# Dilated attention's scores from stacked 128-row operands, two matmuls in place of three

## The chip, the cores and the metric

The kernel runs on one core of a Trainium2 chip. The metric is the device time of one execution in microseconds (us), a median over runs. The core's engines are TensorE (PE; its weight loads are listed apart as PEld), VectorE (DVE), ScalarE (ACT), GpSimd (POOL) and SyncE (SP), which issues the DMAs. Each engine works through its own list of instructions in order, and semaphores hold an instruction until others have been done.

## What is computed

One decoder layer on 512 tokens of width 1024: a half-step gated feed-forward network (FFN), a mixing layer, and a second half-step FFN. The mixing layer projects its normalised input once, runs stick-breaking attention (8 heads) and dilated window attention (12 query heads in three groups, 4 key/value heads), and merges both by gates. The part that the change touches is the dilated scores:

```python
for g, (window, dil) in enumerate(DIL_GROUPS):      # 3 groups
    m = jnp.arange(window // dil + 1)
    idx = t_pos[:, None] - dil * m[None, :]
    ...
    sc = jnp.einsum('bhqd,bhqmd->bhqm', qblk[g], kg).astype(jnp.float32) * scale
    ...
    p = e / den
```

Queries and keys are rotated (rope) before it. A head has 64 channels.

## The kernel before

**Split products.** Every float32 operand of a matmul is kept as two parts: `hi`, rounded to the engine's fp32r format by a ScalarE copy, and `lo`, the rest, `x - hi`, by a VectorE subtraction. A product is three matmuls into one PSUM accumulator: hi by hi, hi by lo, lo by hi (`product`, lines 1207 to 1210).

**Units.** The projections are done in units of 128 output columns: 24 matmuls of 128x512, in two halves of 12 (`Ua`, `Ub`), or, for an output projection of the stick-breaking part, 12 at once (`Us`). Weights come by DMA into a ring of four buffers `w_raw`; ScalarE makes `w_hi` (line 487) and VectorE `w_lo` (line 785) two units ahead of TensorE, and a buffer is loaded anew once its `w_lo` is done.

**The list of steps.** `mix_schedule` writes one list, `MIX_STEPS`, for the mixing layer, and ScalarE, VectorE and TensorE each walk it, doing their part of each step. SyncE has its own loop over the units. The steps that matter here:

- `fin` finishes a projected unit. For a rotated query (`rq`, six of them, head pairs 0 and 1 times three groups) or key (`rk`, two of them) VectorE makes `roped` (line 1074), ScalarE writes `dq_hi` or `dk_hi` (line 681), VectorE `dq_lo` or `dk_lo` (line 1079). One unit holds two heads, on rows (partitions) 0 to 63 and 64 to 127. A dilated head is called j, from 0 to 3, and `a` is j modulo 2.
- `dscores (j, r)`, 16 of them (4 heads, 4 residues): TensorE makes the scores of 128 queries against 512 keys (group 0) and twice against 128 (groups 1, 2), on the head's 64 rows, three matmuls each. VectorE then adds the mask and takes the maximum (line 1138), ScalarE the exponential (line 724).
- `dadd`: VectorE adds the three groups' weights (line 1154), ScalarE scales (line 730). `dturn`: TensorE transposes (line 1453), ScalarE writes `pT_hi` (line 738); `dlo`: VectorE writes `pT_lo` (line 1162). `dpv`: the product with the values (lines 1216, 1218).
- `scores`, `suffix`, `pv`: the same for stick-breaking attention; a head's `pv` needs VectorE's `spA_lo` (line 1109) and `sv` (line 1083).

In the list, two or three halves of units stand between the steps of one dilated block. The finishes of the key and queries of head pair 1 lie among the first dilated blocks; those of pair 0 lie among the stick-breaking steps.

**Memory.** The buffers of pair 0 of the dilated operands overlap the far end of `gsb_tiles`, where the gates are kept, so some gate steps on VectorE wait for `pv_done`.

Of the kernel before, what the change touches and what calls it, by code (L numbers as in the profile page):

```python
# [41 lines left out]
NG = 3  # L42
# [137 lines left out]


ROPES = [u for u in FINS if mix_kind(u)[0] in ("rq", "rk")]

# [4 lines left out]
def build(nc, A, out):  # L188
# [3 lines left out]
    with ctx:  # L192
# [55 lines left out]
        with ExitStack() as mix:  # L248
# [5 lines left out]
            with ExitStack() as att:  # L254
                raw = sb("raw", [P, 2, SEQ], F32, att)
                with ExitStack() as s:
                    spA_hi = sb("spA_hi", [P, 1280], F32R, s)
                    spA_lo = sb("spA_lo", [P, 1280], F32R, s)
                    ebuf = sb("ebuf", [P, 1280], F32, s)

                    sv = sb("sv", [P, 2, BLK, 2 * P], F32R, s)
                    sq_hi = sb("sq_hi", [P, 2, SEQ], F32R, s)
                    sq_lo = sb("sq_lo", [P, 2, SEQ], F32R, s)
                    sk_hi = sb("sk_hi", [P, 2, SEQ], F32R, s)
                    sk_lo = sb("sk_lo", [P, 2, SEQ], F32R, s)
# [3 lines left out]
                dq_hi = [None, None]  # L269
                dq_lo, dk_hi, dk_lo, dv = ([None, None] for _ in range(4))  # L270

                def dl_buffers(jp, where):
                    dq_hi[jp] = sb(f"dq_hi{jp}", [P, NG, SEQ], F32R, where)
                    dq_lo[jp] = sb(f"dq_lo{jp}", [P, NG, SEQ], F32R, where)
                    dk_hi[jp] = sb(f"dk_hi{jp}", [P, SEQ], F32R, where)
                    dk_lo[jp] = sb(f"dk_lo{jp}", [P, SEQ], F32R, where)
# [4 lines left out]
                unused = sb("unused", [P, 4616], F32, att)  # L281
                gsb_tiles = sb("gsb_tiles", [P, KD, SEQ], F32, att)
# [64 lines left out]
        op_hi_done = sem("op_hi_done")  # L347
        op_lo_done = sem("op_lo_done")
        z_done = sem("z_done")
        soft_step = sem("soft_step")  # L350
# [35 lines left out]
        def head_rows(h):  # L386
            return slice(HD * (h % 2), HD * (h % 2) + HD)

        def v_parts(t):
# [34 lines left out]
        def _(sp):  # L424
# [32 lines left out]
            ffn(FFN_A, A["w13a"], A["w2a"], True)  # L457
            for u in range(MIX, GATE):
                load(u, 0, A["wmix"][u - MIX])
            for u in range(GATE, END):  # L460
                c, n = GATE_COLS[(u - GATE) % 2]
                load(u, 0, A["wgate"][(u - GATE) // 2, :, c:c + n])
            for u in range(END, WO):
# [17 lines left out]
        def _(act):  # L481
# [153 lines left out]
            for kind, w in MIX_STEPS:  # L635
# [23 lines left out]
                elif kind == "fin":  # L659
# [6 lines left out]
                    elif what in ("rq", "rk"):  # L666
                        act.wait_ge(rope_step, 2 * (ROPES.index(w) + 1))
                        dst = dq_hi[pair][:, g, :] if what == "rq" else dk_hi[pair][:]
                        src = roped[:]
# [109 lines left out]
        def _(dve):  # L779
# [205 lines left out]
            def take_out(w):  # L985

                what, pair, g = mix_kind(w)
                if w - 2 >= MIX:
                    dve.wait_ge(op_lo_done, w - 2 - MIX + 1)
                dve.wait_ge(unit_done, w + 1)  # L990
# [39 lines left out]
            for kind, w in MIX_STEPS:  # L1030
# [9 lines left out]
                elif kind == "gate":  # L1040
                    dve.wait_ge(unit_done, w + 1)
                    if w >= END - 4:
                        dve.wait_ge(pv_done, 2 * SB_PAIRS + 2)
# [11 lines left out]
                elif kind == "fin":  # L1055
# [4 lines left out]
                    if what in "qk":  # L1060
                        hi, lo = (sq_hi, sq_lo) if what == "q" else (sk_hi, sk_lo)
                        dve.wait_ge(op_hi_done, fin)
                        dve.tensor_tensor(lo[:, pair % 2, :], src, hi[:, pair % 2, :].bitcast(F32),
                                          ALU.subtract).then_inc(op_lo_done, 1)
                    elif what in ("rq", "rk"):
# [4 lines left out]
                        if t:  # L1070
                            dve.wait_ge(op_lo_done, n)
# [3 lines left out]
                        hi = dq_hi[pair][:, g, :] if what == "rq" else dk_hi[pair][:]  # L1075
                        lo = dq_lo[pair][:, g, :] if what == "rq" else dk_lo[pair][:]
                        dve.wait_ge(rope_step, 2 * t + 2)
                        dve.wait_ge(op_hi_done, fin)
                        dve.tensor_tensor(lo, roped[:], hi.bitcast(F32), ALU.subtract).then_inc(op_lo_done, 1)
                    else:  # L1080
                        hi, lo = v_parts(sv[:, pair % 2, :, :] if what == "v" else dv[pair][:])
                        dve.wait_ge(op_hi_done, fin)
                        dve.tensor_tensor(lo,
# [122 lines left out]
        def _(pe):  # L1206
# [14 lines left out]
            def bank_free(u0, i):  # L1221
# [12 lines left out]
                else:  # L1234
                    pe.wait_ge(op_lo_done, last - MIX + 1)

# [127 lines left out]
            for kind, w in MIX_STEPS:  # L1364
# [18 lines left out]
                elif kind == "scores":  # L1383
                    hp, a = w // 2, w % 2
                    rows = slice(HD * a, HD * a + HD)
                    pe.wait_ge(op_lo_done, through(("q", hp, 0), ("k", hp, 0)))
                    if w == 0:
# [30 lines left out]
                elif kind == "pv":  # L1418
                    hp = w // 2
                    pe.wait_ge(op_lo_done, through(("v", hp, 0)))  # L1420
                    pe.wait_ge(a_split, 3 * w + 3)
# [8 lines left out]
                elif kind == "dscores":  # L1430
# [3 lines left out]
                    own = slice(r * P, (r + 1) * P)  # L1434
                    pe.wait_ge(op_lo_done, through(("rq", jp, NG - 1), ("rk", jp, 0)))
# [19 lines left out]
                elif kind == "dpv":  # L1455
                    jp = w // 2
                    pe.wait_ge(op_lo_done, through(("rv", jp, 0)))
                    pe.wait_ge(pt_split, DIL * (w + 1))
# [105 lines left out]
```

## Time and profile before

| | |
|---|---|
| median of 3 runs | 1127.63 us (1126.98 to 1127.87) |
| profiled execution, its own time | 1127.22 us |
| profiled execution, its span | 1125.3 us |
| TensorE busy | 1101.4 us, 98% |
| VectorE busy | 770.2 us, 68% |
| ScalarE busy | 543.7 us, 48% |
| granted TensorE clock, mean | 0.997 |

The span runs from the first to the last instruction; the execution's own time holds 1.9 us more around it. Times below are us from the start of the span. The mixing layer lies at about 400 to 660 us, the dilated scores at 525.2 to 648.3 us. Busy TensorE time counts pipelined matmuls, so starts of consecutive instructions say more than durations do.

### The profile page before, as it was taken

The page shows a single profiled execution, that of the slowest core. Times are in us where ns is not written, and L with a number is a line of the kernel's source. Part 1 is how long each engine was busy: PE and PEld are TensorE (multiplying, and loading weights), DVE is VectorE, ACT ScalarE, POOL GpSimd, SP SyncE. Part 2 cuts the span into 40 slices and gives each one's busy share as a digit, 9 for nine tenths or more (in the row PEclk, how much of TensorE's full clock was granted, in tenths as well). Part 3 has the DMA queues.
Part 4 walks back from the last instruction along what each step waited for, and adds up shares of the span by engine and source line. Part 5 has one row for each costly group of instructions (what it writes and reads, how often), then busy time and mean ns, then how long its engine had stood idle before and what let it go on. Part 6 is the DMA issues. An engine that isn't in the chain of part 4 may idle for free.

```text
span 1125.3 us, 15594 instructions
## 1 busy us (share of the span) xinstructions
PE 1101.4 (98%) x6033; PEld 943.5 (84%) x6033; DVE 770.2 (68%) x1090; ACT 543.7 (48%) x870; POOL 2.7 (0%) x6
## 2 busy tenths in 40 slices
PE   8999999999999999999999999999999999999996
PEld 6888899988998788877777778788898899889985
DVE  7876378745868778678765556667774578637864
ACT  6554155523644456567755543425552355415642
POOL 0000000000000000000000000000000000000000
PEclk9999999999999999999999999999999999999999
DMA  8323233332324212111112113422233323333222
GB/s 295 96 75 113 75 113 113 113 94 94 93 73 131 79 39 75 56 38 53 51 57 75 52 57 96 142 94 94 90 104 106 95 94 113 94 94 113 82 68 75
DMA packets 34295, 103.18 MB, mean 92 GB/s; under 512 B 4144, under 2 KB 7472, under 8 KB 34224
## 3 DMA queue, kind: packets, MB, share of 16 engines
q1 hardware_dynamic: 34224, 102.21, 28.9%
q8 instruction: 47, 0.77, 0.3%
q14 instruction: 24, 0.20, 0.1%
HBM read 100.10 MB, written 2.10 MB: 91 GB/s over the span
## 4 chain that ended last, share of the span: by engine, by line
PE 85%; DVE 6%; ACT 4%; issue 3%; SPq 1%; DMA 1%; POOL 0%; POOLq 0%; DVEq 0%; ACTq 0%
PE acc_pair L1208 24%; PE acc_pair L1209 24%; PE acc_pair L1210 24%; PE pair_bank L1208 2%; PE pair_bank L1210 2%; PE pair_bank L1209 2%; DVE w_lo L785 1%; PE bank L1208 1%; PE bank L1210 1%; PE bank L1209 1%; ACT rope L646 1%; ACT w_hi L487 1%; DMA w_raw<-in_w13a 1%; PE bank L1216 1%; PE bank L1218 1%
## 5 line engine op out<-in xcount | busy, mean ns | idle before, releaser
L1208 PE MATMUL acc_pair<-xg_hi,w_hi 128*128 128x512 f32 (+1 forms) x693 | 265.5, 383 | 1.5 <-DVE w_lo L1016 1.5
L1209 PE MATMUL acc_pair<-xg_lo,w_hi 128*128 128x512 f32 (+1 forms) x693 | 259.8, 375 | 0.0
L1210 PE MATMUL acc_pair<-xg_hi,w_lo 128*128 128x512 f32 (+1 forms) x693 | 259.1, 374 | 0.0
L487 ACT ACTIVATE w_hi<-w_raw 128x1024 fp32r<-128x1024 f32 (+3 forms) x159 | 154.3, 976 | 147.9 <-PE acc_pair L1210 147.3
L785 DVE TENSOR_TENSOR w_lo<-w_raw,w_hi 128x1024 fp32r<-128x1024 f32 (+3 forms) x159 | 178.6, 1126 | 42.3 <-ACT w_hi L487 41.3
L1210 PEld LDWEIGHTS acc_pair<-xg_hi,w_lo 128*128 128x128 f32 x693 | 130.5, 188 | 24.6
L1208 PEld LDWEIGHTS acc_pair<-xg_hi,w_hi 128*128 128x128 f32 x693 | 130.8, 189 | 23.1 <-issue 2.8
L1209 PEld LDWEIGHTS acc_pair<-xg_lo,w_hi 128*128 128x128 f32 x693 | 131.0, 189 | 19.9 <-issue 0.7
L1210 PE MATMUL acc_pair<-hid_hi,w_lo 128*128 128x512 f32 x352 | 138.8, 394 | 0.0
L1209 PE MATMUL acc_pair<-hid_lo,w_hi 128*128 128x512 f32 x352 | 138.2, 393 | 0.0
L1208 PE MATMUL acc_pair<-hid_hi,w_hi 128*128 128x512 f32 x352 | 136.9, 389 | 0.0
L956 DVE SCALAR_TENSOR_TENSOR x<-acc_pair,x 128x512 f32<-128x512 f32 x56 | 38.7, 691 | 113.7 <-PE acc_pair L1210 113.6
L1209 PEld LDWEIGHTS acc_pair<-hid_lo,w_hi 128*128 128x128 f32 x352 | 66.1, 188 | 15.1
L1208 PEld LDWEIGHTS acc_pair<-hid_hi,w_hi 128*128 128x128 f32 x352 | 66.1, 188 | 14.4
L1210 PEld LDWEIGHTS acc_pair<-hid_hi,w_lo 128*128 128x128 f32 x352 | 66.2, 188 | 13.4
L519 ACT ACTIVATE s_hi<-s_raw 128x1536 fp32r<-128x1536 f32 x35 | 52.1, 1488 | 47.7 <-DVE s_raw L857 47.7
L872 DVE TENSOR_TENSOR s_lo<-s_raw,s_hi 128x1536 fp32r<-128x1536 f32 x35 | 61.5, 1758 | 13.7 <-ACT s_hi L519 13.7
L884 DVE TENSOR_TENSOR acc_pair<-acc_pair,ysum 128x512 f32<-128x512 f32 x35 | 24.5, 700 | 56.1 <-PE acc_pair L1210 56.1
L1208 PE MATMUL acc_pair<-t_hi,s_hi 128*128 128x256 f32 x210 | 59.5, 283 | 2.6 <-ACT acc_pair L571 2.6
L1210 PE MATMUL acc_pair<-t_hi,s_lo 128*128 128x256 f32 x210 | 59.4, 283 | 0.0
L1209 PE MATMUL acc_pair<-t_lo,s_hi 128*128 128x256 f32 x210 | 59.3, 282 | 0.0
L534 ACT ACTIVATE gate<-gate 128x512 f32<-128x512 f32 x44 | 27.6, 627 | 50.0 <-DVE gate L886 50.0
(220 smaller groups left out, 2059.7 us busy)
## 6 DMA issues: line engine op xcount, KB each, us to landing
w_raw<-in_w13b SPq DMA_DIRECT2D x44, 512.0 KB, 3.6
w_raw<-in_w13a SPq DMA_DIRECT2D x40, 512.0 KB, 3.8
w_raw<-in_wmix SPq DMA_DIRECT2D x22, 512.0 KB, 3.5
w_raw<-in_w2a SPq DMA_DIRECT2D x16, 512.0 KB, 3.6
w_raw<-in_w2b SPq DMA_DIRECT2D x16, 512.0 KB, 3.5
w_raw<-in_wgate SPq DMA_DIRECT2D x8, 512.0 KB, 3.5
w_raw<-in_wend SPq DMA_DIRECT2D x8, 512.0 KB, 3.5
w_raw<-in_wo SPq DMA_DIRECT2D x8, 512.0 KB, 3.5
```

The lines of the kernel that those rows point to most:

```text
L487: act.activation(w_hi[:, s, 0:width], w_raw[:, s, 0:width], ACT.Copy).then_inc(whi_done, 1)
L519: act.activation(s_hi[:, g % 2], s_raw[:], ACT.Copy).then_inc(s_hi_done, 1)
L534: act.activation(gate[:, f % 2, :], gate[:, f % 2, :], ACT.Silu).then_inc(silu_done, 1)
L646: act.activation(rope2[to:to + HD // 2, t % 2, :].rearrange("c (r p) -> c r p", r=DIL), acc[w % RING][c:c + HD // 2, :].rearrange("c (p r) ...
L785: dve.tensor_tensor(w_lo[:, s, 0:width], w_raw[:, s, 0:width], w_hi[:, s, 0:width].bitcast(F32), ALU.subtract).then_inc(wlo_done, 1)
L872: dve.tensor_tensor(s_lo[:, g % 2], s_raw[:], s_hi[:, g % 2].bitcast(F32), ALU.subtract).then_inc(s_lo_done, 1)
L884: dve.tensor_tensor(late, late, p5, ALU.add).then_inc(p5_added, 1)
L956: dve.scalar_tensor_tensor(x[:, m, :], acc[s][:], scale, x[:, m, :], ALU.mult, ALU.add).then_inc(acc_read[s], 1)
L1208: pe.matmul(o, w_h, r_h, start=first, stop=False, skip_group_check=check)
L1209: pe.matmul(o, w_h, r_l, start=False, stop=False, skip_group_check=check)
L1210: return pe.matmul(o, w_l, r_h, start=False, stop=last, skip_group_check=check)
L1216: pe.matmul(bank[3][:, col:SEQ], v[:, P * a:P * (a + 1)], a_h, start=first, stop=False, skip_group_check=True)
```

## The change

The three matmuls of a scores product become two that use all 128 rows. For head a, a stacked query `dq2[:, a, g]` holds the hi part on the head's own 64 rows and the lo part on the other 64; a stacked key `dk2[:, a]` holds the key's hi part on both halves; and `dk_lo[:, a]` holds the lo part on the head's rows and zeros on the others. Then `dq2` by `dk2` gives hi by hi plus lo by hi, and `dq2` by `dk_lo` gives hi by lo. The same three terms are summed.

- ScalarE writes each head's hi part by an instruction of its own on 64 rows, and VectorE each head's lo part: two instructions of 64x512 in place of one of 128x512, in each of the eight finishes. For queries VectorE writes the lo part to the other head's rows.
- SyncE copies the key's hi part from one half of the rows to the other by two DMAs (64 rows of 2 KB) for each pair. It waits for ScalarE's hi parts of the key first, and stands in SyncE's order ahead of the load of the unit seven after the key's.
- GpSimd writes the zeros, two memsets of 64x512 for each pair, the second pair's after `pv_done` has counted all eight stick-breaking heads.
- A scores step waits for two more semaphores. The count of finished parts is now `split_parts(n)`, since a rotated unit has two.
- The buffers are larger by 1024 words a partition and pair, and the overlap with `gsb_tiles` reaches further: one gate step (unit `GATE + 6`) waits for `pv_done` 10, in place of the last two gate steps.

```diff
+def split_parts(n):
+    return sum(2 if what in ("rq", "rk") else 1 for what, _, _ in MIX_ORDER[:n])
+KEYS = [u for u in FINS if mix_kind(u)[0] == "rk"]
...
+                    dq2[jp] = sb(f"dq2_{jp}", [P, 2, NG, SEQ], F32R, where)
+                    dk2[jp] = sb(f"dk2_{jp}", [P, 2, SEQ], F32R, where)
+                    dk_lo[jp] = sb(f"dk_lo{jp}", [P, 2, SEQ], F32R, where)
...
+        def stacked(w, head):
+            what, pair, g = mix_kind(w)
+            return dq2[pair][:, head, g, :] if what == "rq" else dk2[pair][:, head, :]
...
+            for u in range(MIX, END):
+                if u - 7 in KEYS:
+                    sp.wait_ge(op_hi_done, split_parts(u - 7 - MIX + 1))
+                    for head in (0, 1):
+                        key = stacked(u - 7, head).bitcast(F32)
+                        sp.dma_start(key[head_rows(head + 1), :], key[head_rows(head), :]).then_inc(twin_done, 16)
...
-                    act.activation(dst, src, ACT.Copy).then_inc(op_hi_done, 1)
+                    if what in ("rq", "rk"):
+                        for head in (0, 1):
+                            rows = head_rows(head)
+                            act.activation(stacked(w, head)[rows, :], src[rows, :], ACT.Copy).then_inc(op_hi_done, 1)
+                    else:
+                        act.activation(dst, src, ACT.Copy).then_inc(op_hi_done, 1)
...
+            pool.wait_ge(unit_done, chunk_base(FFN_A, len(CHUNKS) - 1) + 2 * CHUNKS[-1][1])
+            for jp in range(DL_PAIRS):
+                if jp:
+                    pool.wait_ge(pv_done, 2 * SB_PAIRS)
+                for head in (0, 1):
+                    pool.memset(dk_lo[jp][head_rows(head + 1), head, :].bitcast(F32), 0.0).then_inc(zeros_done, 1)
...
-                    if w >= END - 4:
+                    if w == GATE + 6:
                         dve.wait_ge(pv_done, 2 * SB_PAIRS + 2)
...
-                        dve.wait_ge(op_hi_done, fin)
-                        dve.tensor_tensor(lo, roped[:], hi.bitcast(F32), ALU.subtract).then_inc(op_lo_done, 1)
+                        dve.wait_ge(op_hi_done, split_parts(fin))
+                        for head in (0, 1):
+                            rows, hi = head_rows(head), stacked(w, head)
+                            lo = hi[head_rows(head + 1), :] if what == "rq" else dk_lo[pair][rows, head, :]
+                            dve.tensor_tensor(lo, roped[rows, :], hi[rows, :].bitcast(F32),
+                                              ALU.subtract).then_inc(op_lo_done, 1)
...
+                    pe.wait_ge(twin_done, 32 * (KEYS.index(MIX + MIX_ORDER.index(("rk", jp, 0))) + 1))
+                    pe.wait_ge(zeros_done, 2 * (jp + 1))
...
-                    product(bank[0], dq_hi[jp][rows, 0, own], dq_lo[jp][rows, 0, own], dk_hi[jp][rows, :],
-                            dk_lo[jp][rows, :], True, False, True)
-                    for g in (1, 2):
-                        mm = product(bank[1][:, (g - 1) * P:g * P], dq_hi[jp][rows, g, own], dq_lo[jp][rows, g, own],
-                                     dk_hi[jp][rows, own], dk_lo[jp][rows, own], g == 1, g == 2, True)
+                    for g in range(NG):
+                        o = bank[1][:, (g - 1) * P:g * P] if g else bank[0]
+                        keys = own if g else slice(0, SEQ)
+                        pe.matmul(o, dq2[jp][:, a, g, own], dk2[jp][:, a, keys], start=g < 2, stop=False,
+                                  skip_group_check=True)
+                        mm = pe.matmul(o, dq2[jp][:, a, g, own], dk_lo[jp][:, a, keys], start=False, stop=g != 1,
+                                       skip_group_check=True)
```

TensorE's instructions at the first scores step, before (line, operation, output<-operands, size; the sizes are printed as 128 though the operands there have 64 rows):

```order
L1210 MATMUL acc_pair<-xg_hi,w_lo 128x512
L1208 MATMUL pair_bank<-dk_hi,dq_hi 128x512
L1209 MATMUL pair_bank<-dk_lo,dq_hi 128x512
L1210 MATMUL pair_bank<-dk_hi,dq_lo 128x512
L1208 MATMUL pair_bank<-dk_hi,dq_hi 128x128
L1209 MATMUL pair_bank<-dk_lo,dq_hi 128x128
L1210 MATMUL pair_bank<-dk_hi,dq_lo 128x128
L1208 MATMUL pair_bank<-dk_hi,dq_hi 128x128
L1209 MATMUL pair_bank<-dk_lo,dq_hi 128x128
L1210 MATMUL pair_bank<-dk_hi,dq_lo 128x128
L1216 MATMUL bank<-spA_hi,sv 128x512
```

The same place in the changed kernel (`dk_0` and `dq_0` are `dk2` and `dq2` of pair 0):

```order
L1241 MATMUL acc_pair<-xg_hi,w_lo 128x512
L1477 MATMUL pair_bank<-dk_0,dq_0 128x512
L1479 MATMUL pair_bank<-dk_lo,dq_0 128x512
L1477 MATMUL pair_bank<-dk_0,dq_0 128x128
L1479 MATMUL pair_bank<-dk_lo,dq_0 128x128
L1477 MATMUL pair_bank<-dk_0,dq_0 128x128
L1479 MATMUL pair_bank<-dk_lo,dq_0 128x128
L1247 MATMUL bank<-spA_hi,sv 128x512
```

Three of nine matmuls are gone, one of 512 columns and two of 128; what stands ahead and behind is the same.

VectorE's instructions round a finish among the first dilated blocks (a query of pair 1), before:

```order
L1141 TENSOR_SCALAR stats<-stats 128x1
L996 TENSOR_TENSOR raw<-acc_pair,cos 128x512
L1069 TENSOR_TENSOR rope<-rope,sin 128x512
L1074 TENSOR_TENSOR roped<-raw,rope 128x512
L1079 TENSOR_TENSOR dq_lo<-roped,dq_hi 128x512
L1162 TENSOR_TENSOR pT_lo<-bank,pT_hi 128x4x128
L785 TENSOR_TENSOR w_lo<-w_raw,w_hi 128x512
L1150 RECIPROCAL stats<-stats 128x1
L1154 TENSOR_TENSOR prob<-prob 128x128 x2
```

and the same place now:

```order
L1172 TENSOR_SCALAR stats<-stats 128x1
L1025 TENSOR_TENSOR raw<-acc_pair,cos 128x512
L1098 TENSOR_TENSOR rope<-rope,sin 128x512
L1103 TENSOR_TENSOR roped<-raw,rope 128x512
L1109 TENSOR_TENSOR dq_1<-roped,dq_1 64x512 x2
L1193 TENSOR_TENSOR pT_lo<-bank,pT_hi 128x4x128
L814 TENSOR_TENSOR w_lo<-w_raw,w_hi 128x512
L1181 RECIPROCAL stats<-stats 128x1
L1185 TENSOR_TENSOR prob<-prob 128x128 x2
```

The subtraction is two instructions of 64 rows, and `pT_lo` and the `w_lo` of a coming unit stand behind both.

## Rows read from the trace of the kernel before

**Rows 1.** What TensorE waited for from 400 to 700 us (line, releaser, total, times, longest).
```profile
PE bank L1453 <- ACT prob L730: 2.4, 2, 1.6
PE pair_bank L1415 <- DVE spA_lo L1099: 1.4, 1, 1.4
PE bank L1216 <- DVE sv L1083: 0.5, 1, 0.5
```

**Rows 2.** Busy time of each engine in 500 to 524 us.
```profile
500.00:524.00 24.00, 21.99 (x120) 17.91 (x119) 22.39 (x39) 17.63 (x30) 0.00 (x0) 1.00 0.17 55
```

**Rows 3.** Timeline of TensorE, the first scores step (start us, duration us).
```profile
524.84 0.39 PE L1210 MATMUL acc_pair<-xg_hi,w_lo 128*128 128x512 f32 x1
525.16 0.50 PE L1208 MATMUL pair_bank<-dk_hi,dq_hi 64*128 64x512 f32 x1
...
525.96 0.22 PE L1208 MATMUL pair_bank<-dk_hi,dq_hi 64*128 64x128 f32 x1
526.02 0.27 PE L1209 MATMUL pair_bank<-dk_lo,dq_hi 64*128 64x128 f32 x1
...
526.47 0.27 PE L1210 MATMUL pair_bank<-dk_hi,dq_lo 64*128 64x128 f32 x1
526.67 0.51 PE L1216 MATMUL bank<-spA_hi,sv 128*128 128x512 f32 x1
527.01 0.40 PE L1218 MATMUL bank<-spA_lo,sv 128*64 128x512 f32 x1
```

**Rows 4.** The same view, streams with all 128 rows on both sides.
```profile
522.27 0.45 PE L1208 MATMUL acc_pair<-xg_hi,w_hi 128*128 128x512 f32 x1
522.55 0.39 PE L1209 MATMUL acc_pair<-xg_lo,w_hi 128*128 128x512 f32 x1
...
569.00 0.39 PE L1210 MATMUL acc_pair<-xg_hi,w_lo 128*128 128x512 f32 x1
569.23 0.39 PE L1216 MATMUL bank<-pT_hi,dv 128*128 128x512 f32 x1
```

**Rows 5.** Line 714: ScalarE on 64 rows, min/median/max ns of eight.
```profile
L714 ACT ACTIVATE ys_hi<-ysum x8: 619/628/632, 411.0 to 541.1; 64x512 fp32r<-64x512 f32 x8
```

**Rows 6.** Timeline of ScalarE, VectorE and TensorE round one finish of a rotated query.
```profile
548.38 0.63 ACT L681 ACTIVATE dq_hi<-roped 128x512 fp32r<-128x512 f32 x1
549.04 0.60 ACT L738 ACTIVATE pT_hi<-bank 128x512 fp32r<-128x512 f32 x1
549.53 1.05 ACT L487 ACTIVATE w_hi<-w_raw 128x1024 fp32r<-128x1024 f32 x1
...
549.12 0.69 DVE L1079 TENSOR_TENSOR dq_lo<-roped,dq_hi 128x512 fp32r<-128x512 f32 x1 [2.21 <-ACT dq_hi L681]
549.73 0.68 DVE L1162 TENSOR_TENSOR pT_lo<-bank,pT_hi 128x512 fp32r<-128x512 f32 x1
550.62 1.22 DVE L785 TENSOR_TENSOR w_lo<-w_raw,w_hi 128x1024 fp32r<-128x1024 f32 x1 [0.21 <-ACT w_hi L487]
...
553.24 0.66 PE L1453 MATMUL bank<-identf,prob 128*128 128x128 f32 x4 [0.78 <-ACT prob L730]
```

**Rows 7.** Timeline of VectorE and TensorE, a value step in stick-breaking attention.
```profile
475.15 0.69 DVE L1109 TENSOR_TENSOR spA_lo<-ebuf,spA_hi 128x512 fp32r<-128x512 f32 x1
475.87 0.69 DVE L1120 TENSOR_TENSOR ys_lo<-ysum,ys_hi 64x512 fp32r<-64x512 f32 x1
...
475.96 0.48 PE L1216 MATMUL bank<-spA_hi,sv 128*128 128x512 f32 x1
```

**Rows 8.** Timeline of ScalarE and TensorE, two late blocks: scaling and the transposes after it.
```profile
575.79 0.72 ACT L730 ACTIVATE prob<-prob,stats 128x512 f32<-128x512 f32 x1 [2.34 <-DVE prob L1154]
...
578.78 0.60 PE L1453 MATMUL bank<-identf,prob 128*128 128x128 f32 x4
...
649.95 0.72 ACT L730 ACTIVATE prob<-prob,stats 128x512 f32<-128x512 f32 x1 [2.57 <-DVE prob L1154]
...
651.33 0.60 PE L1453 MATMUL bank<-identf,prob 128*128 128x128 f32 x4
```

More of the change, by code:

```diff
@@ L268, in build @@
                 prob = sb("prob", [P, 2, 6 * P], F32, att)
-                dq_hi = [None, None]
-                dq_lo, dk_hi, dk_lo, dv = ([None, None] for _ in range(4))
+                dq2, dk2, dk_lo, dv = ([None, None] for _ in range(4))
                 def dl_buffers(jp, where):
[L273 to L276, printed above, removed]
                     dv[jp] = sb(f"dv{jp}", [P, DIL, 2 * P], F32R, where)
+                    dq2[jp] = sb(f"dq2_{jp}", [P, 2, NG, SEQ], F32R, where)
+                    dk2[jp] = sb(f"dk2_{jp}", [P, 2, SEQ], F32R, where)
+                    dk_lo[jp] = sb(f"dk_lo{jp}", [P, 2, SEQ], F32R, where)
                 dl_buffers(1, att)
@@ L348, in build @@
         op_lo_done = sem("op_lo_done")
+        twin_done = sem("twin_done")
+        zeros_done = sem("zeros_done")
         z_done = sem("z_done")
@@ L457, in _ @@
             ffn(FFN_A, A["w13a"], A["w2a"], True)
[L458 to L462, printed above, removed]
+            for u in range(MIX, END):
[4 more added lines that the diff above has]
+                        sp.dma_start(key[head_rows(head + 1), :], key[head_rows(head), :]).then_inc(twin_done, 16)
+                if u < GATE:
+                    load(u, 0, A["wmix"][u - MIX])
+                else:
+                    c, n = GATE_COLS[(u - GATE) % 2]
+                    load(u, 0, A["wgate"][(u - GATE) // 2, :, c:c + n])
             for u in range(END, WO):
@@ L667, in _ @@
                         act.wait_ge(rope_step, 2 * (ROPES.index(w) + 1))
-                        dst = dq_hi[pair][:, g, :] if what == "rq" else dk_hi[pair][:]
                         src = roped[:]
@@ L680, in _ @@
                         act.wait_ge(pv_done, 2 * SB_PAIRS)
-                    act.activation(dst, src, ACT.Copy).then_inc(op_hi_done, 1)
+                    if what in ("rq", "rk"):
+                        for head in (0, 1):
+                            rows = head_rows(head)
+                            act.activation(stacked(w, head)[rows, :], src[rows, :], ACT.Copy).then_inc(op_hi_done, 1)
+                    else:
+                        act.activation(dst, src, ACT.Copy).then_inc(op_hi_done, 1)
                 elif kind == "scores":
@@ L1074, in _ @@
                         dve.tensor_tensor(roped[:], src, turn, ALU.add).then_inc(rope_step, 1)
-                        hi = dq_hi[pair][:, g, :] if what == "rq" else dk_hi[pair][:]
-                        lo = dq_lo[pair][:, g, :] if what == "rq" else dk_lo[pair][:]
                         dve.wait_ge(rope_step, 2 * t + 2)
-                        dve.wait_ge(op_hi_done, fin)
-                        dve.tensor_tensor(lo, roped[:], hi.bitcast(F32), ALU.subtract).then_inc(op_lo_done, 1)
+                        dve.wait_ge(op_hi_done, split_parts(fin))
+                        for head in (0, 1):
[3 more added lines that the diff above has]
+                                              ALU.subtract).then_inc(op_lo_done, 1)
                     else:
                         hi, lo = v_parts(sv[:, pair % 2, :, :] if what == "v" else dv[pair][:])
-                        dve.wait_ge(op_hi_done, fin)
+                        dve.wait_ge(op_hi_done, split_parts(fin))
                         dve.tensor_tensor(lo,
@@ L1234, in bank_free @@
                 else:
-                    pe.wait_ge(op_lo_done, last - MIX + 1)
+                    pe.wait_ge(op_lo_done, split_parts(last - MIX + 1))
             def unit(u0, i, rhs, ks, before=None, half=None):
@@ L1385, in _ @@
                     rows = slice(HD * a, HD * a + HD)
-                    pe.wait_ge(op_lo_done, through(("q", hp, 0), ("k", hp, 0)))
+                    pe.wait_ge(op_lo_done, split_parts(through(("q", hp, 0), ("k", hp, 0))))
                     if w == 0:
@@ L1419, in _ @@
                     hp = w // 2
-                    pe.wait_ge(op_lo_done, through(("v", hp, 0)))
+                    pe.wait_ge(op_lo_done, split_parts(through(("v", hp, 0))))
                     pe.wait_ge(a_split, 3 * w + 3)
@@ L1434, in _ @@
                     own = slice(r * P, (r + 1) * P)
-                    pe.wait_ge(op_lo_done, through(("rq", jp, NG - 1), ("rk", jp, 0)))
+                    pe.wait_ge(op_lo_done, split_parts(through(("rq", jp, NG - 1), ("rk", jp, 0))))
+                    pe.wait_ge(twin_done, 32 * (KEYS.index(MIX + MIX_ORDER.index(("rk", jp, 0))) + 1))
+                    pe.wait_ge(zeros_done, 2 * (jp + 1))
+                    a = j % 2
                     if n:
@@ L1456, in _ @@
                     jp = w // 2
-                    pe.wait_ge(op_lo_done, through(("rv", jp, 0)))
+                    pe.wait_ge(op_lo_done, split_parts(through(("rv", jp, 0))))
                     pe.wait_ge(pt_split, DIL * (w + 1))
```

6 lines of the change are left out of this document (3 added, 3 removed).

## The prediction

> **What bounds the kernel now.** I read the page's busy shares first: TensorE is busy 98% of the span at the full clock, so outside its few waits whatever it issues is paid. Next, TensorE's waits in the mixing layer [rows 1]: 2.4 us for ScalarE's scaling of `prob` (twice, longest 1.6), 1.4 us for VectorE's `spA_lo`, 0.5 us for VectorE's `sv`. The reader is to see that these are the only places where another engine leads, and that all three chains run through VectorE or ScalarE. Then the busy time of 500 to 524 us [rows 2]: VectorE 22.39 of 24 us, more than TensorE's 21.99. So two regimes take turns: VectorE and ScalarE lead from late in stick-breaking attention through the first dilated blocks (to about 561 us), and TensorE leads after that. The change takes work from TensorE and gives work to the other two; each part counts only where its engine leads.
>
> **What a scores step costs TensorE.** I go by starts [rows 3]. From the last matmul of the unit ahead (524.84) to the second of the stream behind (527.01) are 2.17 us. Two ordinary steps of 512 columns lie in that, 0.23 each (569.00 to 569.23, [rows 4]), so the nine matmuls cost 2.17 - 0.46 = 1.71 us. More than their columns ask: the three of 512 columns take 525.16 to 525.96, 0.80 instead of 0.69, entry takes 0.32 instead of 0.23, the way out 526.47 to 526.67 (0.20 instead of 0.11), and the first of the next stream 0.34 instead of 0.23. Each time the stream changes between 64-row and 128-row operands, some 0.2 us is lost. Between two 128-row streams with different operands there is nothing of the kind (569.00 to 569.23), except 0.05 after 128-column matmuls (522.27 to 522.55 is 0.28) [rows 4].
>
> Now six matmuls on 128 rows: 0.23 + 0.23 for the long ones, 0.06 for the next (525.96 to 526.02), three at 0.11 (526.02 to 526.47 is four steps, 0.45), and the 0.05: together 0.91 us. A step saves 1.71 - 0.91 = 0.80 us. Bounds: if the 0.2 us of each switch had another cause and stayed, only the three matmuls' own steps go, 0.23 + 0.11 + 0.11 = 0.45 us; above it nothing, since all four surcharges are counted.
>
> The Trainium skill's page "TensorE: Matmul & The Clock Gate", section "Back-to-back issue gap", gives N/2.4 + 2.5 ns for a matmul of N columns at the full clock and no price for a change of rows. By it a step saves 0.33 us (768 columns and three matmuls), 11 steps 3.6 us, and the sum below would end at 1129.7. The trace's steps (0.23 for 512 columns, but 0.11 for 128) and its surcharges speak against it.
>
> **What a finish costs ScalarE and VectorE.** Half the rows don't halve the time: ScalarE takes 0.63 us for 64x512 [rows 5] and as much for 128x512 (548.38, [rows 6]); VectorE 0.69 for 64x512 (475.87, [rows 7]) and for 128x512 (549.12, [rows 6]). Back to back, starts are nearer: on ScalarE 0.66 and 0.49 (548.38, 549.04, 549.53), I take 0.55; on VectorE 0.61 (549.12 to 549.73). VectorE's halves wait for both of ScalarE's. So the full price in a chain through both is 0.55 + 0.61 = 1.16 us. Where `w_lo` comes next VectorE had 0.28 us of room ahead of it (549.73 + 0.61 = 550.34, start 550.62), which leaves 0.88.
>
> **Where the eight finishes lie.**
> - `rk` of pair 0 (431 us): VectorE has some room before the value step that needs it. Estimate: 0.2.
> - `rq` group 0 (469 us): VectorE goes on without a pause over `w_lo` to `spA_lo`, which ends at 475.84; TensorE's value step starts at 475.96 [rows 7]. Room 0.12 us, so the 0.88 becomes a wait.
> - `rq` group 1 (479 us): ScalarE's exponentials follow it and VectorE waits for these, so only ScalarE's 0.55 counts. It lasts to the suffix step at 502 us, where TensorE already waits 1.4 us for `spA_lo` [rows 1].
> - `rq` group 2 (507 us): VectorE is full [rows 2] and TensorE waits for its `sv` [rows 1]: 1.16.
> - `rk` of pair 1 and `rq` groups 0 and 1 of pair 1 (539, 548, 557 us): these are in the loop that makes the transposes wait for ScalarE (0.78 at 553.24, [rows 6]; 2.4 in all, [rows 1]). 0.88 + 0.88, and 1.16 for the last, where the coming `w_lo` is of half size and had no room ahead: 2.9.
> - `rq` group 2 of pair 1 (564 us): two more halves of units and the first product with the values lie ahead of the transposes; nothing.
>
> Sum: 0.2 + 0.88 + 0.55 + 1.16 + 2.9 = 5.7 us later at 561 us.
>
> **What TensorE gets back.** The first five scores steps (525 to 557 us) lie where the chain leads: their 0.80 us become longer waits at the transposes. From the sixth on TensorE leads. The chain has room there: scaling ends at 575.79 + 0.72 = 576.51, the transposes start at 578.78, 2.3 us later; the tightest is 650.67 against 651.33, 0.66 [rows 8]. This is less than 0.80, so the last two blocks lose some 0.3 us. Gain: 11 x 0.80 - 0.3 = 8.5 us.
>
> **At no cost.** The key DMAs and SyncE's wait: behind it stand the loads of units 13 and 24, held until the key's hi part is out, but used only some units later (a unit is 24 steps of 0.23, 5.5 us); without that cover a load's landing would show. The copied keys are needed many units later too. The memsets: the second pair run at about 530 us, while VectorE waits for ScalarE; GpSimd does nothing else there. If each took half a microsecond out of VectorE in the loop, 1 us. The new waits of a scores step are met long before; the moved gate wait is on a product that TensorE issues ahead of the very unit that the gate step needs, so it adds nothing.
>
> **Sum.** 5.7 - 8.5 = -2.8 us. The profiled execution took 1127.22 us, so 1124.4; the median of the runs is 0.4 above it: **1124.8 us**, 0.25% less. A measurement of this kernel tells about 0.2%, 2.3 us, from no change.
>
> **Rivals.**
> - **The surcharge stays.** Only the 0.45 us of the removed matmuls are saved: 11 x 0.45 = 5.0, less 5.7, so 0.7 us slower, 1128.3. For it: switches coincide with new operands and banks. Against: the product with the values after a unit has these too and no surcharge [rows 4]. By the page's rule above this case ends at 1129.7; I give it no chance of its own beyond the 15%, since the trace's steps of 0.11 us are not the page's.
> - **The halves cost the full 1.16 at all eight finishes**, the room beside them being my reading of a single pattern: 9.3 - 8.5 = 0.8 us slower, 1128.4. 13%.
> - **Slower: the chain keeps the lead after 561 us.** Mechanism: TensorE's period in a dilated block falls by 0.80 us, and the loop mask, exponential, addition, scaling, with the weight splits between, sets the pace, so that scores steps pay nothing. With none of 11 paid: 5.7 us slower, 1133.3. It decides against the kernel by more than 2.3 us once fewer than (5.7 - 2.3) / 0.80 = 4 steps pay. Against: 2.3 us of room in an ordinary block [rows 8]. 10%.
> - **The finishes are mostly absorbed**, because the loop has waits that I have taken for work: half the price, 2.8 - 8.5 = 5.7 us faster, 1121.9. 12%.
> - My forecast: 50%, of which a fifth ends within 0.2%, since its 2.8 us stand close to that bound; its own range 1123.2 to 1126.
>
> **How the numbers follow.** Faster: 0.40 + 0.12 = 0.52. Slower: 0.10, and 0.01 for the dear end of the second rival. The rest 0.37. The range reaches from the absorbed case, 1121.8, past the two small losses to 1129.8; what it leaves out is chiefly the slower rival.
>
> **What would show it.** In the changed kernel's trace: starts from the unit's last matmul to the second of the next stream 1.37 us apart instead of 2.17, with no 0.34 step; TensorE waiting some 0.8 us for `spA_lo` near 476 us; its waits for ScalarE's scaling rising from 2.4 us in two to some 8 us in four or so, all before 570 us; halves of 0.63 and 0.69 us; no wait for `twin_done` or `zeros_done`. I am wrong if a scores step still takes over 1.2 us, if TensorE reaches 561 us less than 3 or more than 8 us late, or if transposes wait in the late blocks.

## The result

The changed kernel takes 1130.04 us (median of 22 runs, 1126.93 to 1133.69) against 1127.4 us (22 runs, 1125.61 to 1129.52) before: ratio 1.0027, 95% interval 1.0017 to 1.0036. It is slower by 0.27%, where 0.25% faster was forecast. The profiled execution took 1129.77 us, 2.55 more than that of before (1127.22).

TensorE is busy 6.5 us less than before (1101.4), as it should be with 48 matmuls fewer, and yet the span is 2.7 us longer. From the page of the changed kernel, its span and its busy times:

```profile
span 1128.0 us, 15537 instructions
...
PE 1094.9 (97%) x5985; PEld 941.3 (83%) x5985; DVE 774.3 (69%) x1098; ACT 549.1 (49%) x878; POOL 4.8 (0%) x10
```

So the time went into TensorE standing still, or into slower work. What TensorE waits for from 400 to 700 us, in the view of [rows 1]:

```profile
PE bank L1489 <- ACT prob L753: 8.7, 4, 3.7
...
PE bank L1247 <- DVE sv L1114: 1.9, 1, 1.9
PE pair_bank L1446 <- DVE spA_lo L1130: 1.6, 1, 1.6
```

The scaling waits went from 2.4 us in two to 8.7 in four: the prediction said some 8 in four or so. The wait for `sv` is the first surprise: 0.5 us before, 1.9 now. The second surprise stands in no list of waits. Busy time by stretches (columns as in [rows 2]: stretch, its length, busy time with the number of instructions of TensorE, its loads, VectorE, ScalarE and GpSimd, then the granted clock):

```profile
515.00:520.00 5.00, 3.13 (x13) 1.98 (x12) 4.68 (x6) 4.81 (x10) 0.00 (x0) 0.67 0.29 72
520.00:525.00 5.00, 5.00 (x19) 4.11 (x19) 3.89 (x9) 0.63 (x1) 0.00 (x0) 0.65 0.08 33
...
550.00:555.00 5.00, 3.55 (x12) 3.02 (x13) 3.57 (x9) 3.88 (x7) 0.00 (x0) 0.66 0.25 75
...
570.00:575.00 5.00, 4.39 (x15) 3.57 (x16) 3.42 (x7) 3.28 (x6) 0.00 (x0) 0.66 0.16 52
```

The next view is the same of the kernel before, where nothing in these places is below full clock:

```profile
520.00:525.00 5.00, 5.00 (x31) 4.30 (x29) 4.93 (x9) 4.09 (x7) 0.00 (x0) 1.00 0.16 52
...
550.00:555.00 5.00, 4.22 (x21) 3.23 (x20) 4.59 (x11) 2.75 (x5) 0.00 (x0) 1.00 0.31 105
...
570.00:575.00 5.00, 5.00 (x25) 3.75 (x24) 2.52 (x5) 2.70 (x6) 0.00 (x0) 1.00 0.02 3
```

A granted clock of 0.66 over 5 us is 2 x 0.34 x 5 = 3.4 us at 1.2 GHz, the rest at 2.4 GHz. Before, the 520 to 525 stretch had 31 matmuls; now TensorE is busy all through it and gets 19 done. Three low stretches, one of 6.8 us (the first two rows) and two of 3.4, 13.6 us together, lie in the changed kernel's mixing layer and none in that of before. The timeline of TensorE beside the first:

```profile
518.33 0.79 PE L1247 MATMUL bank<-spA_hi,sv 128*128 128x512 f32 x1 [1.87 <-DVE sv L1114]
518.93 0.63 PE L1249 MATMUL bank<-spA_lo,sv 128*64 128x512 f32 x1
519.35 0.52 PE L1247 MATMUL bank<-spA_hi,sv 128*128 128x384 f32 x1
```

Behind the wait of 1.87 us, the step from the second 512-column matmul to the next is 0.42 us; at full clock it is 0.23 [rows 4]. The other two stand beside waits for the scaling:

```profile
540.64 0.66 PE L1489 MATMUL bank<-identf,prob 128*128 128x128 f32 x4 [1.21 <-ACT prob L753]
551.45 1.12 PE L1489 MATMUL bank<-identf,prob 128*128 128x128 f32 x4 [3.73 <-ACT prob L753]
561.29 0.66 PE L1489 MATMUL bank<-identf,prob 128*128 128x128 f32 x4 [1.49 <-ACT prob L753]
570.61 0.66 PE L1489 MATMUL bank<-identf,prob 128*128 128x128 f32 x4 [2.24 <-ACT prob L753]
581.41 0.60 PE L1489 MATMUL bank<-identf,prob 128*128 128x128 f32 x4
...
659.97 0.66 PE L1489 MATMUL bank<-identf,prob 128*128 128x128 f32 x4
```

Read in windows of 0.2 us, the granted clock falls at 516.7 us, 0.2 us into the wait of 1.87; at 550.8, 3.1 us into the wait of 3.73; and at 571.3, 0.7 us after the wait of 2.24. Beside the waits of 1.21 and 1.49 us it stays up. So the falls lie at the long waits, but the length of a wait doesn't set them: the first comes when its wait has hardly begun. The Trainium skill's page "TensorE: Matmul & The Clock Gate", section "What's actually happening", says that a gate lets through all or half of the pulses of a 2.4 GHz clock, by how busy TensorE has been of late; the trace agrees in that its stretches show one or the other. What it costs is read from this kernel's rows, below.

The scores step did what was forecast, 0.80 us less than in [rows 3]:

```profile
530.50 0.39 PE L1241 MATMUL acc_pair<-xg_hi,w_lo 128*128 128x512 f32 x1
...
531.58 0.47 PE L1247 MATMUL bank<-spA_hi,sv 128*128 128x512 f32 x1
531.89 0.39 PE L1249 MATMUL bank<-spA_lo,sv 128*64 128x512 f32 x1
```

From 530.50 to 531.89 are 1.39 us (2.17 before; 1.37 forecast). And the halves, at the finish that [rows 6] shows of the kernel before:

```profile
555.25 1.28 ACT L702 ACTIVATE dq<-roped 64x512 fp32r<-64x512 f32 x2
...
556.63 1.41 DVE L1109 TENSOR_TENSOR dq<-roped,dq 64x512 fp32r<-64x512 f32 x2 [2.86 <-ACT dq L702]
558.07 0.69 DVE L1193 TENSOR_TENSOR pT_lo<-bank,pT_hi 128x512 fp32r<-128x512 f32 x1
558.68 1.22 DVE L814 TENSOR_TENSOR w_lo<-w_raw,w_hi 128x1024 fp32r<-128x1024 f32 x1
```

Two halves take 1.28 us on ScalarE and 1.41 on VectorE. One alone takes 0.63 and 0.69, so the second adds 0.65 and 0.72, not the 0.55 and 0.61 of the prediction, which were steps between unlike instructions. And VectorE comes to `pT_lo` 1.44 us after the start of the subtraction, where it took 0.61 before [rows 6]: 0.83 more.

### The profile page after: what moved, and what is told of

Same layout as the page of the kernel before. It is cut to its first block, busy times and chain, and to the rows that moved or that the text cites. A ratio compares the mean times of both kernels' runs of the same rounds, so it can differ in the third digit from the quotient of the medians.

```text
span 1128.0 us, 15537 instructions
## 1 busy us (share of the span) xinstructions
PE 1094.9 (97%) x5985; PEld 941.3 (83%) x5985; DVE 774.3 (69%) x1098; ACT 549.1 (49%) x878; POOL 4.8 (0%) x10
## 4 chain that ended last, share of the span: by engine, by line
PE 84%; DVE 7%; ACT 4%; issue 3%; SPq 1%; DMA 1%; POOL 0%; POOLq 0%; DVEq 0%; ACTq 0%
PE acc_pair L1239 24%; PE acc_pair L1240 24%; PE acc_pair L1241 24%; PE pair_bank L1239 1%; PE pair_bank L1241 1%; PE pair_bank L1240 1%; DVE w_lo L814 1%; PE bank L1239 1%; ACT rope L665 1%; PE bank L1241 1%; PE bank L1240 1%; ACT w_hi L506 1%; PE bank L1247 1%; PE bank L1249 1%; DMA w_raw<-in_w13a 1%
```

## The experiments

All were timed in five rounds beside the kernel before, which had a median of 1126.97 us beside the first four and 1127.97 beside the last four. My theory after the result: the halves lengthen the chain as forecast, somewhat more than priced, and on top of it TensorE loses its full clock at the longer waits. The rival: the chain alone did it, the halves being simply dearer, with the clock a symptom that costs nothing.

**e1, the scores alone.** Finishes stay one instruction of 128 rows, into the first of the stacked buffers. The kernel leaves out the low-by-high product and multiplies over both heads' rows; its matmuls have the changed kernel's sizes and number.

```diff
-    for head in (0, 1):
-        act.activation(stacked(w, head)[rows, :], src[rows, :], ACT.Copy).then_inc(op_hi_done, 1)
+    act.activation(stacked(w, 0), src, ACT.Copy).then_inc(op_hi_done, 1)
```

> The two-matmul scores alone: each rotated unit is finished by one 128-row instruction on ScalarE and one on VectorE, as before; the operands are not stacked by head (the scores step multiplies the unit's high parts over all 128 rows, and its high by its low parts, for either head, and leaves out low by high). The key DMAs, the zeros and the extra waits stay. My theory (two engines lead until about 561 us, TensorE after it, and a scores step saves 0.80 us): 11 steps pay, 8 to 9 us faster than before, and the waits for ScalarE's scaling grow from 2.4 to some 5 us. If the longer waits alone pull the granted clock down (clock theory), one or two stretches at half clock take 1.7 us each off that: 5 to 8 us faster. If a scores step's saving were not real, or TensorE did not lead later: within 2 us of before.

Measured: 1119.77 us (1118.5 to 1123.38), ratio 0.9939 (0.9922 to 0.9956), 7.2 us faster. So the two-matmul product, its DMAs, memsets and new waits are worth some 7 us; none of the loss is theirs. The expectation was 8 to 9, or 5 to 8 if the clock fell. Its waits for the scaling are four, 6.1 us, and still the mixing layer of the profiled execution keeps the full clock:

```profile
PE bank L1484 <- ACT prob L751: 6.1, 4, 2.5
```

That execution took 1118.53 us at a mean granted clock of 0.995; the slowest of the six took 1123.38 at 0.989.

**e2, the halves alone.** The kernel before, with the finishes in two halves each.

```diff
-    act.activation(dst, src, ACT.Copy).then_inc(op_hi_done, 1)
+    for head in (0, 1):
+        rows = head_rows(head)
+        act.activation(dst[rows, :], src[rows, :], ACT.Copy).then_inc(op_hi_done, 1)
```

> The other part alone: the kernel before, with each rotated unit's high and low part written by two instructions of 64 rows. Three matmuls in a scores step as before, no DMAs, no zeros. By the prediction's sum: 5.7 us later by 561 us, minus nothing, so 1133. By the starts in the changed kernel's trace (0.65 and 0.71 us instead of 0.55 and 0.61) each full price is 1.36 instead of 1.16, so 7 us: 1134.5. Clock theory: beside this the clock falls to half for some 3.4 us after each wait of TensorE near 2 us or more, and the time is another 2 to 5 us longer, 1136 to 1139, with a mean clock of 0.99 instead of 0.997. Rival to the clock: no more than 7 us, and the clock as before.

Measured: 1139.55 us (1137.87 to 1141.7), ratio 1.0111 (1.0094 to 1.0127), 12.6 us slower. Eight halvings that the prediction priced at 5.7 us together cost more than twice that. The granted clock is low in four places, two of them before any dilated scores, 20.5 us together:

```profile
435.00:440.00 5.00, 4.74 (x18) 3.79 (x18) 4.84 (x8) 4.81 (x10) 0.00 (x0) 0.66 0.22 89
...
475.00:480.00 5.00, 3.98 (x16) 2.96 (x15) 4.74 (x9) 0.00 (x0) 0.00 (x0) 0.66 0.24 97
480.00:485.00 5.00, 5.00 (x16) 3.92 (x16) 3.01 (x6) 4.68 (x9) 0.00 (x0) 0.65 0.00 0
```

**e3, the changed kernel with its waits filled.** TensorE gets matmuls of 512 columns whose result nobody reads, into a bank that is free, ahead of the waits that were longest. They can only delay TensorE, unless what it does while it waits matters. Two short waits that stood behind the long ones, for `y_whole` and `pt_split`, are moved ahead of the fillers, since these overwrite a bank.

```diff
+    for _ in range({0: 4, 1: 14, 2: 5, 3: 8}.get(n, 0)):
+        pe.matmul(bank[2], tri[:], xg_hi[:, 0, :], start=True, stop=True, skip_group_check=True)
     pe.wait_ge(p_scaled, n + 1)
```

and the same ahead of the value steps of head 4 (three) and head 6 (seven).

> The changed kernel, with spare matmuls of 128x512 (their results are overwritten) put where TensorE waits longest: 4, 14, 5 and 8 ahead of the first four dilated transposes, 3 and 7 ahead of the fifth and seventh value steps of stick-breaking attention. They fill waits and delay nothing. Clock theory: the granted clock stays at 2.4 GHz there, and the time falls by 3 to 5 us below the changed kernel's, to 0.997 to 1.0 of before. Rival (the time was lost to the longer chain alone, and the clock fell because TensorE waited, at no cost of its own): no change against the changed kernel, 1.0027 of before.

Measured: 1126.89 us (1124.13 to 1129.03), ratio 0.9995 (0.9984 to 1.0006); 3.2 us below the changed kernel (3.6 by the ratios), and the interval doesn't meet the changed kernel's (1.0017 to 1.0036). With 41 matmuls more it is faster. Its twelve runs had mean granted clocks of 0.992 to 0.997, the changed kernel's 22 had 0.984 to 0.993. Its windows and one filled wait:

```profile
515.00:520.00 5.00, 4.82 (x25) 3.33 (x25) 4.84 (x7) 4.81 (x11) 0.00 (x0) 1.00 0.26 63
520.00:525.00 5.00, 5.00 (x31) 4.39 (x30) 4.83 (x9) 2.56 (x4) 0.00 (x0) 1.00 0.12 45
...
550.00:555.00 5.00, 5.00 (x26) 4.14 (x25) 2.00 (x4) 4.80 (x10) 0.00 (x0) 1.00 0.02 3
...
570.00:575.00 5.00, 5.00 (x28) 4.22 (x27) 3.38 (x6) 3.40 (x5) 0.00 (x0) 1.00 0.00 0
```

```profile
545.85 3.47 PE L1490 MATMUL bank<-xg_hi,tri 128*128 128x512 f32 x14 [0.43 <-DVE pT_lo L1193]
549.17 0.66 PE L1493 MATMUL bank<-identf,prob 128*128 128x128 f32 x4
```

The chain is what it was and the time until the scaling is still there, but TensorE works through it, and the matmuls behind it run at 2.4 GHz. The fillers are done in time: from the start of the scaling to the transposes are 0.78 us (548.39 to 549.17), as before (543.81 to 544.58, 0.77). The rival, by which the clock costs nothing, falls. In its mixing layer the profile has one low stretch that the changed kernel's lacks, at 435 to 440 us (0.66), where no filler stands. It begins at 435.3 us beside a wait of only 0.30.

**e5, the halves alone with their waits filled.** e2 with fillers at the same places: `{1: 10, 2: 1, 3: 5}` ahead of the scaling, three and seven ahead of the value steps.

> The halves alone (1139.6 us, 12.6 over before, three stretches of some 3.4 us at half clock), with spare matmuls of 128x512 in the waits: 3 and 7 ahead of the fifth and seventh value steps, 10, 1 and 5 ahead of the second, third and fourth dilated transposes. Clock theory: the three stretches go, and the time falls by 4 to 5 us, to about 1135, leaving 8 us for the chain itself (five finishes at the full 1.36, the others less). Rival (the chain leads there, so a slow TensorE costs little): it stays within 2 us of 1139.6.

Measured: 1136.56 us (1134.49 to 1137.68), ratio 1.0074 (1.0057 to 1.0091). The fillers give back 12.6 - 8.6 = 4.0 us (each against its own runs of before, 1126.97 and 1127.97). What is left, 8.6 us, is the chain's and one low stretch of 3.4 us at 435 to 445 us. The expectation spoke of three low stretches of some 3.4 us in e2, its views show four, two of them of 6.9 and 6.8. At half clock 17 us fewer of them would be worth 8.5 us if TensorE led all through; it got 4.0, since part of the low time lies where it waits or where the chain leads.

**e4, the finishes on GpSimd.** If the chain through ScalarE and VectorE is what the halves hurt, the halves belong on an idle engine. GpSimd makes both parts, with counters of their own.

```diff
+    pool.tensor_copy(stacked(w, head)[rows, :], roped[rows, :]).then_inc(rope_hi_done, 1)
...
+    pool.tensor_tensor(lo, roped[rows, :], hi[rows, :].bitcast(F32),
+                       ALU.subtract).then_inc(rope_lo_done, 1)
```

> The changed kernel, with the eight finishes (two high-part copies, two subtractions each) given to GpSimd, which is idle; ScalarE and VectorE do nothing for them any more, with counters of their own. If the chain through these two engines is what ate the gain: it gets shorter than before the change by 0.6 and 0.6 us a finish, waits of TensorE near 475 to 570 us fall below those of before, no stretch at half clock is left there, and the time is 8 to 14 us below before, about 1115. Against it: GpSimd took 2.5 us for two 128x512 products at the kernel's end, so four instructions may last 4 to 5 us a finish; if they block VectorE's instructions, or the single roped buffer is held too long, the time is no better than before.

Measured: 1121.73 us (1120.23 to 1125.81), ratio 0.9957 (0.9939 to 0.9974), 5.2 us faster than before, less than the 8 to 14 expected. TensorE still waits 5.2 us for the scaling, in three waits: GpSimd's four instructions take some 4.3 us a finish, and VectorE's instructions beside them get longer (a `w_lo` of 1024 columns 2.10 us at 539.96 instead of 1.22). The kernel has two low stretches, of 3.4 and 6.8 us, and the first has no wait ahead. Windows, then TensorE's timeline at it:

```profile
475.00:480.00 5.00, 5.00 (x19) 4.03 (x19) 4.76 (x8) 4.87 (x10) 1.95 (x3) 0.66 0.00 2
...
545.00:550.00 5.00, 5.00 (x14) 3.94 (x14) 2.58 (x5) 4.51 (x8) 3.03 (x4) 0.50 0.02 5
```

```profile
474.59 0.39 PE L1252 MATMUL bank<-sq_hi,sk_lo 64*128 64x512 f32 x1
...
475.08 0.61 PE L1258 MATMUL bank<-spA_hi,sv 128*128 128x512 f32 x1
475.49 0.63 PE L1260 MATMUL bank<-spA_lo,sv 128*64 128x512 f32 x1
```

The 64-row scores of stick-breaking attention run without a pause, and behind them the steps are 0.41 instead of 0.23. A wait is thus not the only thing that goes ahead of a fall; what these scores have to do with it was not tried apart.

**e6, the finishes on GpSimd in the kernel before.** Is e4's gain the change's, or the offload's? Here each finish is one copy and one subtraction of 128 rows, and the scores stay at three matmuls.

```diff
+    pool.tensor_copy(hi, roped[:]).then_inc(rope_hi_done, 1)
+    pool.wait_ge(rope_hi_done, t + 1)
+    pool.tensor_tensor(lo, roped[:], hi.bitcast(F32), ALU.subtract).then_inc(rope_lo_done, 1)
```

> The kernel before, with the eight finishes given to GpSimd as one copy and one subtraction on 128 rows each; three matmuls in a scores step as before. It parts the 5.2 us that GpSimd's finishes with the two-matmul scores gained on before. If the two-matmul scores are worth their 0.80 us at 11 to 12 steps under GpSimd's finishes, this kernel is 9 us slower than that one, near 1130, since GpSimd slows VectorE's instructions beside it (casts 0.68 instead of 0.43 us). If instead the offload is what gained: about 1122, as there.

Measured: 1123.86 us (1121.04 to 1126.89), ratio 0.9966 (0.9953 to 0.9979), 4.1 us faster. Most of e4's gain is the offload's: 4.1 of 5.2 us, and the difference isn't clear of noise (0.9957 and 0.9966 have overlapping intervals). TensorE's wait for the scaling is down to one of 0.9 us. Its GpSimd and VectorE at the first finish:

```profile
430.80 0.61 POOL L791 CAST dk_hi<-roped 128x512 fp32r<-128x512 f32 x1 [430.35 <-DVE roped L1098]
431.49 1.50 POOL L793 TENSOR_TENSOR dk_lo<-roped,dk_hi 128x512 fp32r<-128x512 f32 x1
431.88 1.67 DVE L1128 TENSOR_TENSOR spA_lo<-ebuf,spA_hi 128x512 fp32r<-128x512 f32 x1
```

**e7, e4 with its waits filled.** Fillers `{0: 4, 1: 10, 3: 4}` ahead of the scaling and five ahead of the value step of head 6.

> Two-matmul scores, finishes on GpSimd, and spare matmuls in the waits: 4, 10 and 4 ahead of the first, second and fourth dilated transposes, 5 ahead of the seventh value step. Without them the trace had two stretches of some 3.4 us at half clock, at 475 us (no long wait ahead of it) and at 544 us (after a wait of 2.77 us). Clock theory: the second goes, the first may stay; 1.5 to 2 us below 1121.7, so about 1120. Rival: unchanged.

Measured: 1120.87 us (1119.07 to 1122.64), ratio 0.9937 (0.992 to 0.9954): 7.1 us, 0.6%, faster than before, the best of the kernels that compute the whole. By the ratios it is 0.0020, 2.3 us, below e4, and 0.0029, 3.3 us, below e6: with a finish on GpSimd and the clock held up, the two-matmul scores, with the four instructions a finish that they ask of GpSimd (e6's two take 2.1 us), are worth some 3 us. Both differences are estimates, since the intervals still overlap. The low stretch at 475 us, where no filler stands, is gone too, and the second has moved to 550 to 560 us (0.81 and 0.84), with 3.4 us instead of 6.8.

**e8, the changed kernel again**, unedited, to see whether its low stretches are its own.

> The changed kernel, unchanged, beside the others on the same chip: about 1130, 1.0027 of before, 3 us above the one with spare matmuls in its waits (1126.9). The number and the place of the stretches at half clock may differ from the first profile.

Measured: 1130.17 us (1129.09 to 1134.25), ratio 1.0025 (1.0013 to 1.0037). Its windows:

```profile
480.00:485.00 5.00, 3.98 (x14) 3.21 (x14) 3.67 (x6) 1.04 (x2) 0.00 (x0) 0.66 0.09 31
...
520.00:525.00 5.00, 3.15 (x12) 2.30 (x11) 3.78 (x5) 4.56 (x9) 0.00 (x0) 0.69 0.36 105
...
550.00:555.00 5.00, 1.25 (x7) 0.79 (x6) 4.84 (x11) 2.17 (x4) 0.00 (x0) 0.76 0.73 207
555.00:560.00 5.00, 5.00 (x15) 4.02 (x14) 2.02 (x4) 4.83 (x9) 0.00 (x0) 0.55 0.02 6
...
570.00:575.00 5.00, 2.74 (x14) 2.00 (x13) 4.87 (x12) 2.38 (x4) 0.00 (x0) 1.00 0.20 52
```

Again low at about 520 and 550 (there for 6.8 us, into the next row), not at 570, but at 480: the stretches come back near the same waits, yet which of them fall differs from one execution to the next. That fits a spread of 6.8 us over the changed kernel's first 22 runs, against 3.9 before.

The clock's price shows without any filler too, since each timed run has its mean granted clock. Of those 22 runs, the nine at 0.988 or less took 1131.13 to 1133.69 us, the thirteen at 0.989 or more 1126.93 to 1130.17. In e8 the five at 0.986 or less took 1131.83 to 1134.25, the seven others 1129.09 to 1130.3. This goes over the whole span, not the mixing layer alone: e8's profiled execution is 4.1 us behind the first one's at 407 us already, ahead of all finishes, which is why the traces are aligned below.

## Why the prediction was wrong

To see where the sum went, I take the delay of TensorE against the kernel before at fixed steps. All traces are first laid on one another at the suffix step at 428 us, the last ahead of the first finish (before 428.43, after 427.82, e3 426.33). From e3 I also take off the 1.6 us by which its delay jumps at its low stretch at 435 to 440 us. What is left of e3 is the chain without the clock. The starts of before at the transposes, besides those in [rows 6] and [rows 8]:

```profile
535.21 0.60 PE L1453 MATMUL bank<-identf,prob 128*128 128x128 f32 x4
...
561.07 0.66 PE L1453 MATMUL bank<-identf,prob 128*128 128x128 f32 x4
571.07 0.60 PE L1453 MATMUL bank<-identf,prob 128*128 128x128 f32 x4
...
657.28 0.60 PE L1453 MATMUL bank<-identf,prob 128*128 128x128 f32 x4
```

and those of e3:

```profile
538.36 0.66 PE L1493 MATMUL bank<-identf,prob 128*128 128x128 f32 x4 [0.28 <-ACT prob L753]
...
568.34 0.65 PE L1493 MATMUL bank<-identf,prob 128*128 128x128 f32 x4
577.72 0.63 PE L1493 MATMUL bank<-identf,prob 128*128 128x128 f32 x4
...
656.39 0.63 PE L1493 MATMUL bank<-identf,prob 128*128 128x128 f32 x4
```

| step (start before) | predicted delay | changed kernel | e3 without clock |
|---|---|---|---|
| value step, head 4 (475.96) | 1.1 | 1.7 | 1.8 |
| value step, head 6 (515.03) | 2.8 | 3.9 | 3.9 |
| first transposes (535.21) | 2.8 | 6.0 | 3.7 |
| fourth transposes (561.07) | 5.7 | 10.2 | 7.8 |
| fifth transposes (571.07) | 4.9 | 11.0 | 7.2 |
| last transposes (657.28) | -2.8 | 3.3 | -0.4 |

For example: fourth transposes 570.61 - 561.07 + 0.61 = 10.15 in the changed kernel, and 568.34 - 561.07 + 2.10 - 1.6 = 7.8 in e3.

- **The step that failed: "TensorE is busy 98% of the span at the full clock, so outside its few waits whatever it issues is paid."** The prediction went on from the clock of before as if it were fixed and priced a longer wait at its length. The differences between the last two columns give the clock's price: 2.4 us from the stretch at 515 to 525, nothing more at 550, where the chain led, and 1.4 more at 570; 3.8 us by 571 us, 3.7 at the end. That is a little over half of the 6.8 us that 13.6 us at half clock would cost if TensorE led all through. e3 bears it out: 3.2 us back. Without this term the kernel would have come out within 0.2% of before, as e3 did.
- **The finishes: right mechanism, too small a term.** 7.8 us by 561 instead of 5.7. The room of 0.28 us ahead of `w_lo` was there; the price was wrong. Beside [rows 6], in the finish shown above, ScalarE's start to VectorE's start grew by 0.64 us (1.38 for 0.74), VectorE's to `pT_lo` by 0.83 (1.44 for 0.61), and from there to `w_lo` it shrank by 0.28 (0.61 for 0.89): 1.19 us, not 0.88. e3 has the same: from scaling to scaling, the three finishes in the loop cost 1.19, 1.19 and, without room, 1.50 us, together 3.9 instead of 2.9. The step that erred took starts of unlike neighbours in [rows 6] for the price of a repeated one: 0.55 and 0.61, where a second half adds 0.65 and 0.72, and 0.1 more on VectorE, since `pT_lo` overlapped the end of the single subtraction (549.73 against 549.81) and no longer does (558.07 against 558.04). The other 1.1 us are there by the value step of head 6: 0.3 from the first finish (0.5, not 0.2), some 0.6 from the same prices, and 0.2 that I can't place. e5 agrees: its fourth transposes start at 571.29, so 571.29 - 561.07 - 0.89 - 1.6 = 7.7 with the same two corrections.
- **The scores step: right.** 0.78 against 0.80, the surcharge of a change between 64-row and 128-row streams gone with it. From the fifth transposes to the last the changed kernel won back 11.0 - 3.3 = 7.7, the forecast's 7.7 to a tenth; e3, 7.5, and from the fourth on 8.2, where the sum had 8.5. The rival that the surcharge stays falls. So does the estimate from the Trainium skill's page "TensorE: Matmul & The Clock Gate", section "Back-to-back issue gap" (0.33 us a step); that the result is near the 1129.7 which that rule gave is chance.
- **The slower rival** (the chain keeps the lead after 561 us) ended on the right side with the wrong reason: scores steps paid in full from the sixth on, and the late transposes have no wait. The others fall too. The finishes were not mostly absorbed: 7.8 us, not half of 5.7. And the full price at all eight was not paid: seven of them at 1.16 would be 8.1 us by 561, and that e3 and e5 show 7.8 and 7.7 is chance, since the price was higher; but the room counted (1.19 beside 1.50 in the loop), the first finish cost 0.5, and past the eighth, between the fourth and fifth transposes, e3 still won 0.6.
- **At no cost: right.** The key DMAs landed in 2.3 to 2.8 us, the memsets took 0.52 each, and TensorE's waits name neither.

The sum again, with what was measured at the last transposes: 7.8 - 8.2 + 3.7 - 0.6 = 2.7 us slower, as are the spans (1128.0 and 1125.3). The 0.6 is by how much the changed kernel's execution was ahead at the suffix step at 428 us, before any finish: scatter. What stays open is what decides whether a stretch falls. Falls stand beside waits of 1.87, 2.24 and 3.73 us, not beside 1.49 us here and 2.5 in e1, but beside 0.30 in e3 and with no wait at all in e4. What is shown is that the filled places kept the clock in e3, and that the time falls with it.

## What to carry to other kernels

A wait added to TensorE costs its length and, if it lets the clock fall, the work behind it at half speed: here 3.8 us on top of 7.8. Before adding work to an engine that TensorE waits for, look at which waits are already long, and price their growth with that loss; matmuls that nobody reads, placed ahead of such a wait, get it back, but the better cure is to take the work off the chain (GpSimd: 4.1 us even without the change). Not all of the low time is paid, so half of it is an upper bound. And splitting an instruction by rows doubles its price: price the second half at its full duration (0.65 and 0.72 us here), not at a step between unlike instructions that overlap.

## What the runs showed of the hardware

- **Waits and the clock.** Beside the falls above, the size: 0.42 us for a step of 512 columns instead of 0.23.
- **Rows and streams.** A product of 128 rows costs TensorE no more than one of 64 (0.23 for 512 columns, 0.11 for 128), and leaving the 64-row form saved 0.33 us a scores step beyond the columns (0.78 less 0.45).
- **GpSimd beside VectorE.** A GpSimd copy of 512 elements took 0.61 us and a subtraction 1.50 on 128 rows, and no less on 64 (queries 0.70 and 1.45 on average in e4). In e6, VectorE's subtraction at 431.88 lasted 1.67 instead of 0.69 and ended at 433.55, 0.56 after GpSimd's (431.49 + 1.50 = 432.99), as though it had been held until then. The Trainium skill's page "SBUF — State Buffer", section "Who interferes with whom", says that a VectorE instruction with two inputs in SBUF contends with a GpSimd instruction that reads SBUF, and that the one that comes later is blocked; by that rule it would run after 432.99, and the trace agrees. The offload still gained 4.1 us; that VectorE's and ScalarE's own instructions were gone is the likely reason.
